# Modulation sums on VectorE in fused steps of 1024 columns instead of on GpSimd

## The edit

The tiles of `w_ada` become 48 of 128x1024 (six rows of the modulation by eight blocks of 128 inputs). VectorE takes all: one multiplication, then seven fused multiply-adds into one accumulator per row, 24 tiles behind the splits of the first mixer's units `gq`, `gk`, `gv`, and 24 behind those of the join's units `gb`, `wb`, `wo`. TensorE sums each finished row over the partitions with eight matmuls. GpSimd and the second mixer have none of it. The tile `mod_t` moves in memory, and the load of `c` is issued ahead of the first unit's.

```diff
-        ADA, ADA_2, ADA_HALF = 30, 10, 18
...
+        ADA_GLA = {("gq", 0): (0, 3), ("gq", 1): (3, 6), ("gk", 0): (6, 9), ("gk", 1): (9, 12),
+                   ("gv", 0): (12, 15), ("gv", 1): (15, 18), ("gv", 2): (18, 21), ("gv", 3): (21, 24)}
+        ADA_JOIN = {("gb", 0): (24, 26), ("gb", 1): (26, 30), ("gb", 2): (30, 34), ("gb", 3): (34, 38),
+                    ("wb", 0): (38, 39), ("wb", 1): (39, 40), ("wb", 2): (40, 41), ("wb", 3): (41, 42),
+                    ("wo", 0): (42, 44), ("wo", 1): (44, 46), ("wo", 2): (46, 48)}
         def ada_in(s):
-            if s < ADA_2:
-                return Xt[:, 2048 * (s % 2):2048 * (s % 2) + 2048]
-            if s < ADA_HALF:
-                return Xt[:, 2048 * ((s + 1) % 2):2048 * ((s + 1) % 2) + 2048]
-            return Xt[:, 2048 + 1024 * (s % 2):3072 + 1024 * (s % 2)]
+            return X[:, s % 4, :] if s < 24 else at_(22016 + 1024 * (s % 4), 1024)
         def ada_acc(s):
-            if s < ADA_2:
-                return at_(24976 + 256 * (s % 4), 256)
-            if s < ADA_HALF:
-                return at_(26112 + 256 * (s % 2), 256)
-            return at_(26112 + 128 * ((s - ADA_HALF) % 4), 128)
+            return at_(24976, 1024) if s < 24 else at_(15360, 1024)
         def ada_load(e, w, s):
-            if ADA_2 <= s < ADA_2 + 2:
-                w.wait_ge(*at_point("oa"))
-            elif s in (ADA_HALF, ADA_HALF + 1):
-                w.wait_ge(*at_point("ada_sum", ADA_HALF - 2))
-            elif s >= 2:
-                w.wait_ge(*at_point("ada_sum", s - 2))
-            cols = ada_cols(s)
-            k = s % 2 + (2 if s >= ADA_HALF else 0)
-            e.dma_start(ada_in(s).rearrange("p (h n) -> p h n", n=1024),
-                        inp["w_ada_2"][cols[0]:cols[-1] + 1].rearrange("h p n -> p h n")).then_inc(
-                            dm_mw[k].sem, dm_mw[k].up(("ada", s), by=16))
-        def ada_pool(e, w, s):
-            x = ada_in(s).rearrange("p (h n) -> p h n", n=1024)
-            h = len(ada_cols(s))
-            w.wait_ge(*at_point("c_act"))
-            w.wait_ge(*at_point("ada", s))
-            v = x.rearrange("p h (c n) -> p h c n", c=NC)
-            e.tensor_tensor(v, v, bc(ct.unsqueeze(1).unsqueeze(3), [128, h, NC, 128]), ALU.mult).then_inc(G.sem, G.up())
-            for n in (512, 256):
-                w.wait_ge(*G.now())
-                e.tensor_tensor(x[:, :, 0:n], x[:, :, 0:n], x[:, :, n:2 * n], ALU.add).then_inc(G.sem, G.up())
-            w.wait_ge(*G.now())
-            read = {10: None, 11: None, 18: 16, 19: 16, 20: 17, 21: 17}.get(s, s - (4 if s < 10 or s > 21 else 2))
-            if read is not None and read >= 0:
-                w.wait_ge(*at_point("ada_read", read))
-            e.tensor_tensor(ada_acc(s).rearrange("p (h n) -> p h n", n=128), x[:, :, 0:128], x[:, :, 128:256],
-                            ALU.add).then_inc(G.sem, G.up(("ada_sum", s)))
-        def ada_pe(e, w, s):
-            key = ("mods", int(s >= ADA_2))
-            if s in (0, ADA_2):
-                bank(w, key)
-                held.add(bank_of[key])
-            w.wait_ge(*at_point("ada_sum", s))
-            for j, n in enumerate(ada_cols(s)):
-                ins = e.matmul(psum(key)[:, n:n + 1], ada_acc(s)[:, 128 * j:128 * j + 128], one, start=True, stop=True)
-            last = s in (ADA_2 - 1, ADA - 1)
-            ins.then_inc(P.sem, P.up(("ada_read", s), *([("ps", key)] if last else [])))
-            if last:
-                held.discard(bank_of[key])
-        def ada_dve(e, w, part):
-            key = ("mods", part)
-            cols = slice(2 * ADA_2, 48) if part else slice(0, 2 * ADA_2)
-            w.wait_ge(*at_point("ps", key))
+            if s >= 24:
+                w.wait_ge(*at_point("pv_pe", NB - 1))
+            if s % 24 >= 4:
+                w.wait_ge(*at_point("ada_used", s - 4))
+            e.dma_start(ada_in(s), inp["w_ada_2"][s]).then_inc(dm_mw[s % 4].sem, dm_mw[s % 4].up(("ada", s), by=16))
+        def ada_loads(e, w, span):
+            for s in range(span[0] + 4, span[1] + 4):
+                if s // 24 == span[0] // 24:
+                    ada_load(e, w, s)
+        def ada_dve(e, w, span):
+            for s in range(*span):
+                cc = s % NC
+                acc = ada_acc(s)
+                w.wait_ge(*at_point("c_act"))
+                w.wait_ge(*at_point("ada", s))
+                if cc == 0:
+                    if s % 24:
+                        ada_sums(e, w, s // NC - 1)
+                    ins = e.tensor_scalar(acc, ada_in(s), ct[:, 0:1], None, ALU.mult)
+                else:
+                    w.wait_ge(*V.now())
+                    ins = e.scalar_tensor_tensor(out=acc, in0=ada_in(s), scalar=ct[:, cc:cc + 1], in1=acc, op0=ALU.mult,
+                                                 op1=ALU.add)
+                ins.then_inc(V.sem, V.up(("ada_used", s)))
+        def ada_sums(e, w, k):
+            cols = slice(8 * k, 8 * k + 8)
+            w.wait_ge(*at_point("ps", ("mods", k)))
             w.wait_ge(*at_point("ada_bias"))
-            e.tensor_tensor(md[:, cols], psum(key)[:, cols], bd[:, cols], ALU.add).then_inc(
-                V.sem, V.up(("free", key), ("mod_done", part)))
+            e.tensor_tensor(md[:, cols], psum(("mods", k))[:, 0:8], bd[:, cols], ALU.add).then_inc(
+                V.sem, V.up(("free", ("mods", k)), ("mod_done",)))
+        def ada_pe(e, w, k):
+            ps = bank(w, ("mods", k))
+            w.wait_ge(*at_point("ada_used", 8 * k + 7))
+            for j in range(8):
+                ins = e.matmul(ps[:, j:j + 1], ada_acc(8 * k)[:, 128 * j:128 * j + 128], one, start=True, stop=True)
+            ins.then_inc(P.sem, P.up(("ps", ("mods", k))))
...
-            ada_load(e, w, 0)
-            ada_load(e, w, 1)
+            for s in range(4):
+                ada_load(e, w, s)
+            spans = {U[name]: span for name, span in ADA_GLA.items()}
             for m in range(U["gl", 0], U["sqkv", 0]):
                 load(e, w, m + R + 1)
-                if U["gq", 0] <= m <= U["gv", 3]:
-                    ada_load(e, w, 2 + m - U["gq", 0])
+                if m in spans:
+                    ada_loads(e, w, spans[m])
...
-            for s in range(ADA_2):
-                ada_pool(e, w, s)
...
                     cols_major(e, w, (name, s, 0), v, 0)
+                    if (name, s) == ("gk", 0):
+                        ada_pe(e, w, 0)
                     cols_major(e, w, (name, s, 1), v, 128, ("used", m))
-                    for i in {("gk", 0): (0, 1, 2), ("gk", 1): (3,)}.get((name, s), ()):
-                        ada_pe(e, w, i)
...
-                ada_pe(e, w, 4 + s)
+                    if (s, blk) == (1, 1):
+                        ada_pe(e, w, 1)
+                    if (s, blk) == (3, 2):
+                        ada_pe(e, w, 2)
...
-            w.wait_ge(*at_point("ada_sum", ADA_2 - 1))
+            w.wait_ge(*at_point("ada_used", 23))
...
                     split_lo(e, w, U[name, s] + 1)
+                    ada_dve(e, w, ADA_GLA[name, s])
                     put_dve(e, w, (name, s, 1), dst[:, 2 * s + 1, :], psum((name, s, 1)), (name, "dve"))
...
                 split_lo(e, w, U["gv", s] + 1)
+                ada_dve(e, w, ADA_GLA["gv", s])
                 for blk in (1, 3):
                     put_dve(e, w, ("gv", s, blk), VV[:, blk, s * 256:(s + 1) * 256], psum(("gv", s, blk))[:, 0:256], ("gv_out",))
+            ada_sums(e, w, 2)
...
-        def sliding_pool(e, w):
-            for s in range(ADA_2, ADA):
-                ada_pool(e, w, s)
...
-                w.wait_ge(*at_point("ada_sum", ADA - 1 if s >= 2 else ADA_HALF - 1))
                 w.wait_ge(*at_point("ps", ("wa", s, j)))
                 w.wait_ge(*at_point("ga", s, j))
                 e.tensor_tensor(MA[:, 2 * s + j, :], psum(("wa", s, j)), SG[:, j, :], ALU.mult).then_inc(
...
-                    for i in {(0, 1): (16,), (0, 4): (17,), (1, 0): (18, 19), (1, 1): (20, 21), (1, 2): (22, 23), (1, 3): (24,),
-                              (1, 4): (25,), (1, 5): (26, 27), (2, 1): (28, 29)}.get((n, g), ()):
-                        ada_pe(e, w, i)
...
+            for s in range(24, 28):
+                ada_load(e, w, s)
+            spans = {U[name]: span for name, span in ADA_JOIN.items()}
             for m in range(U["gb", 0], U["wo", 0]):
                 load(e, w, m + R + 1)
+                ada_loads(e, w, spans[m])
...
                 cols_major(e, w, ("gb", s, 0), v, 0)
+                if s == 2:
+                    ada_pe(e, w, 3)
...
+                if s == 1:
+                    ada_pe(e, w, 4)
...
+                    if (s, blk) == (2, 2):
+                        ada_pe(e, w, 5)
...
                 split_lo(e, w, U["gb", s] + 1)
+                ada_dve(e, w, ADA_JOIN["gb", s])
             for s in range(4):
                 split_lo(e, w, U["wb", s] + 1)
+                ada_dve(e, w, ADA_JOIN["wb", s])
```

(43 more changed lines are left out.)

## The program it belongs to

```python
def first_block(x, ...):                      # 512 tokens of 1024
    h = rmsnorm(x, norm_mix_g)
    gq, gk, gv, gr, glr, sq, sk, sv, gate_a, gate_b = split(h @ w_in)
    y_a = gated_linear_attention(gq, gk, gv, gr, glr) @ w_branch_a
    y_b = sliding_window_attention(sq, sk, sv) @ w_branch_b
    x = x + (sigmoid(gate_a) * y_a + sigmoid(gate_b) * y_b) @ w_out
    return x + peer_layer(rmsnorm(x, norm_ffn_g), ...)     # 16384 experts, top 16 of 8 heads
def second_block(x, c, ...):
    mod = silu(c) @ w_ada + b_ada             # 1024 by 6144: six rows of 1024
    shift1, scale1, gate1, shift2, scale2, gate2 = split(mod, 6)
    h = rms_norm(x, g_mix) * (1 + scale1) + shift1
    x = x + gate1 * (mixers(h) @ w_out)
    h2 = rms_norm(x, g_ffn) * (1 + scale2) + shift2
    x = x + gate2 * peer_ffn(h2, ...)
    return rms_norm(x, g_final)
```

## The kernel as it stood

| | |
|---|---|
| time, median of 3 runs | 3596.01 us (3593.99 to 3603.71) |
| profiled execution | 3594.1 us, span 3592.3 us |
| mean granted TensorE clock | 0.966 |
| TensorE busy | 3348.2 us (93%) |
| VectorE busy | 2675.2 us (74%) |
| ScalarE busy | 1400.8 us (39%) |
| GpSimd busy | 1072.3 us (30%) |
| GpSimd, first operation on `w_ada` | 28.32 us |
| GpSimd, gap between first and second mixer's sums | 139.8 to 253.1 us |
| GpSimd, last sums | about 432 us |

### Profiler output for the unedited kernel

The page is one execution under the profiler, slowest core; times in us unless marked ns, Lnnn a source line. Parts: engine busy times, 40 slices in busy tenths (PEclk is TensorE's granted clock), DMA queues, the critical chain, the costliest instruction groups (busy, mean ns, idle before and its releaser), DMA issues. The chain is left out here.

```text
span 3592.3 us, 46446 instructions
## 1 busy us (share of the span) xinstructions
PE 3348.2 (93%) x18703; PEld 2955.8 (82%) x18703; DVE 2675.2 (74%) x4561; ACT 1400.8 (39%) x1899; POOL 1072.3 (30%) x652
## 2 busy tenths in 40 slices
PE   8998899999899899999999899799989899999998
PEld 7967558889889898788887786789989899888887
DVE  4458653359889796788888497559888897788888
ACT  4322452233333575333333445333333575333333
POOL 6516700003444341333332000003444331233332
PEclk9998999999999999999999999899999999999999
DMA  6313323238888899899997120227788799899996
GB/s 224 112 55 129 106 65 117 88 108 277 280 287 295 273 347 329 322 363 357 360 359 267 53 71 7 100 80 256 281 297 282 264 353 335 333 364 365 353 365 248
DMA packets 330505, 855.56 MB, mean 238 GB/s; under 512 B 22257, under 2 KB 188065, under 8 KB 297138
## 3 DMA queue, kind: packets, MB, share of 16 engines
q1 hardware_dynamic: 256562, 584.12, 46.3%
q0 software_dynamic: 73728, 268.47, 20.8%
HBM read 746.58 MB, written 105.93 MB: 237 GB/s over the span
## 5 line engine op out<-in xcount | busy, mean ns | idle before, releaser
L293 PE MATMUL ps<-ht_hi,parts 128*128 128x384 f32 (+2 forms) x5088 | 1386.5, 350 | 80.8 <-DVE parts L276 80.8
L293 PEld LDWEIGHTS ps<-ht_hi,parts 128*128 128x128 f32 x5088 | 947.3, 193 | 127.9 <-DVE parts L276 91.6
L276 DVE TENSOR_TENSOR parts<-ring,parts 128x2048 fp32r<-128x2048 f32 (+1 forms) x317 | 743.3, 2347 | 347.6 <-ACT parts L268 347.4
L268 ACT ACTIVATE parts<-ring 128x2048 fp32r<-128x2048 f32 (+1 forms) x317 | 606.4, 1913 | 829.6 <-PE ps L1525 677.2
L293 PE MATMUL ps<-ht_lo,parts 128*128 128x384 f32 (+2 forms) x2544 | 884.1, 348 | 0.0
L1888 POOL DMA_INDIRECT scr<-in_p_rows_u,cst x256 | 442.4, 1728 | 902.2 <-DVE scr L1758 588.9
L335 ACT ACTIVATE scr<-ps 128x384 f32<-128x384 f32 (+2 forms) x497 | 244.5, 505 | 999.7 <-PE ps L293 938.3
L1888 POOL DMA_INDIRECT scr<-in_peer_v,cst x256 | 375.9, 1468 | 770.1 <-DVE xres L1775 617.9
L1525 PE MATMUL ps<-parts,ht_lo 128*128 128x512 f32 x2304 | 530.1, 390 | 6.5 <-DVE ht_lo L1852 6.5
L1525 PE MATMUL ps<-parts,ht_hi 128*128 128x512 f32 x2304 | 529.3, 390 | 4.5 <-DVE ht_hi L1852 4.5
L1525 PEld LDWEIGHTS ps<-parts,ht_lo 128*128 128x128 f32 x2304 | 434.3, 189 | 97.3 <-DVE ht_lo L1852 6.9
(11 more groups left out here) (255 smaller groups left out, 2782.8 us busy)
## 6 DMA issues: line engine op xcount, KB each, us to landing
ring<-in_peer_u SPq DMA_DIRECT2D x128, 1024.0 KB, 8.4
ring<-in_peer_v SPq DMA_DIRECT2D x128, 1024.0 KB, 7.6
hbuf<-scr SPq DMA_DIRECT2D x128, 384.0 KB, 7.6
gbuf<-scr SPq DMA_DIRECT2D x96, 512.0 KB, 8.6
scr<-gbuf SPq DMA_DIRECT2D x64, 768.0 KB, 9.3
scr<-hbuf SPq DMA_DIRECT2D x64, 768.0 KB, 11.9
ring<-in_w_in SPq DMA_DIRECT2D x35, 1024.0 KB, 5.4
xres<-in_w_ada SPq DMA_DIRECT2D x18, 1024.0 KB, 7.4
```

The source lines that it names most:

```text
L268: e.activation(halves(m)[0], slot_view(m)[:, 0:units[m][0]], ACT.Copy).then_inc(A.sem, A.up(("hi", m)))
L276: e.tensor_tensor(lo, slot_view(m)[:, 0:units[m][0]], hi.bitcast(F32), ALU.subtract).then_inc(V.sem, V.up(("lo", m), ("slot", m)))
L293: ins = e.matmul(ps, l, r, start=(i == 0), stop=(i == n - 1))
```

## A guess before measuring

GpSimd's sums were taken to act by what they slow and hold, with TensorE saturated in the first mixer and VectorE limiting the second's first part; 12 plus 5 us off, less 4, net 13: 3583 us, between 3567 and 3597.

## On the chip

Faster: a run takes 0.71% less time than it did.

The changed kernel takes 3571.42 us (median of 9 runs, 3566.43 to 3583.58), the kernel before 3598.94 us (median of 9 runs beside them): the ratio is 0.9929, 95% interval 0.9915 to 0.9943.

A forecast was written before the change was run, and what follows sets the result against it.

The forecast's parts named there:

- VectorE is the limit in the second mixer's first part, its projections, beside GpSimd: Second mixer's first part: VectorE is the limit, 26.73 of 30 us busy beside 22.21 of GpSimd; TensorE has 20.13.
- Contention takes a quarter of VectorE's time, 18 us, and 12 of it lie on TensorE's path: Second mixer's first part: a quarter off GpSimd's about 75 busy us saves some 18 us, 12 on TensorE's path.
- The gain lies in that first part: Second mixer's first part: the contention saving, 12 us on TensorE's path, was counted from GpSimd's busy time there.
- Plus the 5 us of TensorE's wait for GpSimd in the second mixer: Second mixer's first part: TensorE waits once for GpSimd, 5.3 us; removing that adds 5 us, making 17 us off.
- The first mixer absorbs its 24 operations: First mixer: TensorE is saturated and VectorE has room, so half of 61.6 us of fused operations is absorbed.
- 4 us for the join and for TensorE's six waits for a finished sum: Join and TensorE's sum waits: some delay lands before the merged rows; 4 us charged against the gain.
- The strongest way to the other side: Join: its 24 operations, 31 us, fully on the path, second mixer gives 17: 3610 us; slower by over 0.3%, chance 0.13.

## Looking back

### Why the prediction held, and where it failed

The forecast was 3583 us, between 3567 and 3597, most likely faster; 3571.42 us was measured. The direction was right, and so was the second mixer as the place, but the size was half: 13 us less was forecast, 27.5 less measured. Two terms were far off and partly cancelled. That the time lies in the range is in part luck: with the second mixer's 53.2 us and the 4 us forecast for the cost, it would have been about 3547 us, outside it.

The main cause of the gain is that VectorE no longer stands still beside GpSimd in the second mixer: in its projections the same 95 instructions of VectorE take 56.29 us instead of 91.44, and the second mixer as a whole is 53.2 us shorter. With GpSimd's multiplications and all but the last addition of each step taken out of the second mixer of the kernel before, its loads, matmuls and waits left in place, the kernel took 3556.41 us, 44.6 us less; with the same arithmetic put back into the changed kernel on idle memory it took 3611.66 us, 40 us more than the 3571.42 of the changed kernel.

- **VectorE is the limit in the second mixer's first part, its projections, beside GpSimd.** Right. It was busy 91.44 of 99.90 us there while TensorE had 76.35; the same 95 instructions take 56.29 us after the change, and TensorE has 67.46 of 68.60.
- **Contention takes a quarter of VectorE's time, 18 us, and 12 of it lie on TensorE's path.** This is the step that failed first. The quarter came from the mean over 480 us of a split, VectorE's remainder of a unit of weights (3193 against 2347 ns), which mixes splits beside GpSimd with splits beside nothing; in this part alone a split took 3996 ns and takes 2284. Nor is it a share: a 0.28 us product took 3.69 us and ended with the GpSimd operation that had begun before it. So a small operation can lose more than a large one, and 35 of 91 us went (91.44 to 56.29) in this part alone, nearly all on the path since VectorE was its limit (31.3 us shorter). The Trainium skill, "SBUF — State Buffer", "Who interferes with whom", says that an operation of VectorE with two inputs in SBUF contends with a GpSimd instruction that reads SBUF and not with one that only writes it, and that the port pair the two share is an exclusive lock. The trace agrees: with GpSimd doing memsets for the same time (69.83 us busy) a split stayed at 2275 ns and the part took 76.3 us, and beside GpSimd's sums reductions (1220 ns) and copies from PSUM (410 and 419 ns) were never stretched.
- **The gain lies in that first part.** Only 31.3 of 53.2 us did. The scores and outputs behind it, where GpSimd ran on until 432 us, gave 21.9, with the granted clock of the part rising from 0.92 to 1.00. With the arithmetic alone taken out the whole second mixer fell from 277.5 to 235.0 us, so by subtraction 10.7 of the 53.2 us belong to the loads, the small matmuls and the waits that left it, and to what GpSimd still did in that run. For the scores and outputs alone the arithmetic was worth 13.8 us taken out (177.6 to 163.8) and 6.9 us put back (155.7 to 162.6); what made the rest of the 21.9 stays open.
- **Plus the 5 us of TensorE's wait for GpSimd in the second mixer.** Misplaced, and worth next to nothing. That wait of 5.3 us stands in the first 248 us of the trace, so it was the first mixer's. It went, but TensorE now waits 4.9 us for a split at nearly the same place, where it had waited 0.3, because six operations of VectorE, 13.4 us of work, stand in front of that split (read from the trace; no run moved them).
- **The first mixer absorbs its 24 operations.** Wrong: it grew by 12.4 us. VectorE had room by its busy time, but not at the right moment: it stood 8.8 us waiting for ScalarE's logarithms with the last tiles of the modulation's first row behind them, and TensorE waited 7.4 us for that row in the middle of a unit, with a granted clock of 0.66 in the mean of the 20 us around the wait. With TensorE's first sum moved behind the unit's second half the wait was 3.7 us and the first mixer 6.6 us shorter, but the kernel took 3568.78 us, no measurable difference from 3571.42.
- **4 us for the join and for TensorE's six waits for a finished sum.** Mis-sized. The join grew by 9.9 us: a wait of 2.2 us for one sum, three rows of 16 matmul records of about 1.9 us each (5.7 us) that had stood in the second mixer before, and a granted clock of 0.96 in its first 39.5 us instead of 1.00. That sum is argued from the trace; no run took the join's work away alone. First mixer and join together cost 22.3 us, not 4.

The arithmetic is then 53.2 - 22.3 = 30.9 us by the start of the experts, of which 3.2 went in the remaining 2925 us of the two profiles, less than the spread of the runs (17 us for the changed kernel). The strongest way to the other side, that the join's half of the operations comes fully onto the path (31 us), did not happen: 9.9 did.

### What to carry to other kernels

Before work is given to GpSimd as free, look in the timeline for operations of VectorE that end when a GpSimd operation ends; beside GpSimd work that reads SBUF, even a small operation with two operands in SBUF can last as long as GpSimd's own (3.69 us instead of 0.28 here). Take the price from the stretch where both run and not from a mean over the kernel, and compare groups within that stretch with the same form elsewhere. Work moved into an engine's idle time needs a look at what that engine waits for just ahead of it: idle time in the mean is not idle time before the consumer.

### What the runs showed of the hardware that was not expected

- GpSimd at nearly equal busy time cost 30.1 us in the second mixer's projections when it read (74.07 us busy; 98.7 against 68.6 us), and 7.7 us when it only wrote (69.83 us busy; 76.3).
- An operation of 128x4 or 128x16 without a second tensor was held as well: the scalar operation on 128x16 (L360) took 727 ns in the mean in the projections of the kernel before, 831 beside memsets, and takes 174 with GpSimd idle; one on 128x4 in the scores took 909 ns in the mean up to 433 us, while GpSimd worked, and takes 162.
- Moving one sum took 6.6 us from the first mixer and was followed, in one profile, by a lower granted clock in later stretches with the same instructions (0.95 against 1.00), which lasted 8.5 us longer in all. Why the clock was lower there no run shows; the profile it is set against was the shortest of nine runs, whose mean clocks lie between 0.966 and 0.971.
